# A hybrid encoder block: tapered slot groups, PE's sums added ahead of the last dot product, and a final norm shared by three engines

**Profiler page.** One profiled execution on the slowest core, in us unless ns is written; L12 is line 12 of the kernel. 1 busy time (PEld: TensorE's weight loads), 2 busy tenths in 40 slices (PEclk: granted clock), 3 DMA queues, 4 the chain that ended last, 5 costly groups with the idle time before them and its releaser, 6 DMA issues.

```text
span 629.2 us, 5078 instructions; the slowest of 8 cores (621.1 to 629.2 us)
## 1 busy us (share of the span) xinstructions
PE 486.6 (77%) x1624; PEld 284.6 (45%) x1624; DVE 387.4 (62%) x816; ACT 194.2 (31%) x473; POOL 200.4 (32%) x150
## 2 busy tenths in 40 slices
PE   0899989698999725996798597768578588756874
PEld 0688777587865602453345244325234233322331
DVE  4987588987963784383663665556457339434344
ACT  3638736133421213113311513311421323112113
POOL 1333560821000352442242153334143253433300
PEclk9899999888999857787687699779788897988788
DMA  8776434000997499999999999999999999999980
GB/s 262 234 242 227 151 101 167 1 33 2 299 328 276 145 312 333 349 340 347 334 324 338 343 345 338 336 332 342 341 344 347 324 337 336 346 341 344 324 335 33
DMA packets 26122, 171.99 MB, mean 273 GB/s; under 512 B 3312, under 2 KB 4720, under 8 KB 8048
## 3 DMA queue, kind: packets, MB, share of 16 engines
q0 software_dynamic: 18432, 134.23, 62.4%
q1 hardware_dynamic: 7664, 37.44, 18.1%
HBM read 171.13 MB, written 0.52 MB: 273 GB/s over the span
## 4 chain that ended last, share of the span: by engine, by line
PE 32%; DMA 25%; ACT 5%; issue 4%; DVE 2%; POOL 1%; DVEq 0%; POOLq 0%; ACTq 0%
PE ps L1279 26%; DMA wout<-peer_uv,e_rows 15%; DMA vring<-peer_uv,e_rows 10%; PE ps L1241 4%; ACT e_wts L1214 2%; PE ps L1256 1%; ACT e_diag L1221 1%; DVE e_junk L1145 1%; ACT L1191 1%; ACT e_acts L1209 1%; POOL uring L991 0%; PE ps L1249 0%; POOL wout L991 0%; ACT e_ss L1186 0%; ACT e_junk L1171 0%
## 5 line engine op out<-in xcount | busy, mean ns | idle before, releaser
L1279 PE MATMUL ps<-wb,e_diag 128*128 128x512 f32 x168 | 94.8, 719 | 48.0 <-ACT e_diag L1221 48.0
L1279 PE MATMUL ps<-wout,e_diag 128*128 128x512 f32 x160 | 90.4, 722 | 27.6 <-ACT e_diag L1221 27.6
L1279 PEld LDWEIGHTS ps<-wb,e_diag 128*128 128x128 f32 x168 | 37.9, 231 | 100.7 <-ACT e_diag L1221 53.6
L1279 PE MATMUL ps<-uring,e_diag 128*128 128x512 f32 x88 | 56.1, 796 | 29.3 <-ACT e_diag L1221 29.3
L1145 DVE SCALAR_TENSOR_TENSOR e_junk<-wb,e_h 128x1024 f32<-128x1024 f32 x42 | 51.1, 1225 | 42.7 <-DMA wb<-peer_uv,e_rows 42.0
L1145 DVE SCALAR_TENSOR_TENSOR e_junk<-wout,e_h 128x1024 f32<-128x1024 f32 x42 | 51.0, 1224 | 39.0 <-DMA wout<-peer_uv,e_rows 38.8
L991 POOL DMA_INDIRECT wb<-peer_uv,e_rows x41 | 44.5, 1085 | 84.1 <-PE ps L1279 78.1
L1279 PEld LDWEIGHTS ps<-wout,e_diag 128*128 128x128 f32 x160 | 36.4, 232 | 77.0 <-issue 45.1
L991 POOL DMA_INDIRECT wout<-peer_uv,e_rows x42 | 46.0, 1095 | 74.4 <-PE ps L1279 71.7
L1209 ACT ACTIVATE e_acts<-e_dots 128x4 f32<-128x4 f32 x32 | 6.6, 207 | 183.6 <-DVE e_junk L1145 183.6
L1279 PEld LDWEIGHTS ps<-uring,e_diag 128*128 128x128 f32 x88 | 21.7, 256 | 60.2 <-ACT e_diag L1221 33.7
(11 more groups left out here) (250 smaller groups left out, 805.5 us busy)
## 6 DMA issues: line engine op xcount, KB each, us to landing
wout<-w_out SPq DMA_DIRECT2D x1, 4096.0 KB, 16.7
wa<-w_query SPq DMA_DIRECT2D x2, 2048.0 KB, 13.8
m_xraw<-xT SPq DMA_DIRECT2D x7, 512.0 KB, 10.0
m_xst<-x SPq DMA_DIRECT2D x7, 512.0 KB, 4.3
wa<-w_z SPq DMA_DIRECT2D x2, 1024.0 KB, 10.9
wa<-w_i SPq DMA_DIRECT2D x2, 1024.0 KB, 16.8
wb<-w_swq SPq DMA_DIRECT2D x1, 2048.0 KB, 12.9
wb<-w_q SPq DMA_DIRECT2D x1, 2048.0 KB, 16.3
```

Of the source, the lines that this page charges most:

```text
L1279: done = mm(bank(B_Y + half), diag[:, slot % DIAGS], vr[slot % RING][:, HALVES[half]], start=(slot == 0), stop=(slot == ON_PE - 1))
```

**Old kernel.**

| what | us |
|---|---|
| median of three runs (631.69 to 634.56) | 631.84 |
| the profiled execution | 630.99 |
| its span, slowest cores (2 and 7) | 629.2 |
| its other cores | 621.1 to 628.2 |

**Computes.**

```python
def _peer(h, wq, subkeys, u, v):            # h: rmsnorm of x, [T, 1024]
    q = (h @ wq).reshape(T, 8, 256)         # 8 heads
...
    sc, ci = lax.top_k(cand, 16)            # 16 experts a head, of 16384
    idx = e1 * PEER_NKEYS + e2
    gates = softmax(sc)
...
        act = gelu(einsum('td,thkd->thk', xb, u[ib]))
        a = act * gb
        return einsum('thk,thkd->td', a, v[ib])

def reference(x, ...):
        x = x + mixed @ w_out[l]            # recurrence and window attention
        x = x + _peer(_rmsnorm(x, norm2_g[l]), ...)
    return _rmsnorm(x, final_norm_g)        # x * rsqrt(mean(x^2) + eps) * g
```

**Patch.**

- ScalarE's groups are no longer all of four: the last eight slots go as 2, 2, 1, 1, 1, 1 (TAPER). Each group of those with slots that VectorE adds (126 and 127) signals its weight on its own. TensorE's code and the gathers are as before.
- VectorE adds TensorE's two sums to x between the dot of slot 126 and that of slot 127. Slot 126 is then added whole, slot 127 in two halves, each signalled (`xf`).
- GpSimd, after its last gather, multiplies each half of x by the final norm's weights into `h2` (`xgf`).
- ScalarE squares half 0, VectorE squares half 1. When the root is there, ScalarE scales half 0 of `h2` (`fin0`), VectorE half 1 (`fin1`).
- `inverse_root` on one column takes three steps instead of four: the first two become one instruction.

```diff
 def inverse_root(nc, s, r, x, tmp):
-    s.step(nc.vector.tensor_tensor(tmp, r, r, ALU.mult))
-    s.step(nc.vector.tensor_tensor(tmp, tmp, x, ALU.mult))
+    if r.shape[1] == 1:
+        s.step(nc.vector.scalar_tensor_tensor(tmp, r, r, x, ALU.mult, ALU.mult))
+    else:
...
         RING, DIAGS, SET = 12, 8, 4
+        TAPER = (2, 2, 1, 1, 1, 1)
         ON_PE = NHK - 2
+        sizes = [SET] * ((NHK - sum(TAPER)) // SET) + list(TAPER)
+        GROUPS = [slice(sum(sizes[:n]), sum(sizes[:n + 1])) for n in range(len(sizes))]
...
             for half in range(2):
-                sp.wait_ge(S["fin"], half + 1)
+                sp.wait_ge(S[f"fin{half}"], 1)
                 sp.dma_start(a["out"][:, HALVES[half]], h2[:, HALVES[half]]).then_inc(out_sem, 16)
...
                 gather(s)
+            pool.wait_ge(gf_in, 16)
+            for half, cs in enumerate(HALVES):
+                pool.wait_ge(S["xf"], half + 1)
+                nc.gpsimd.tensor_tensor(h2[:, cs], xown[:, cs], grow[:, cs], ALU.mult).then_inc(S["xgf"], 1)
...
             for slot in range(NHK):
                 h, k = divmod(slot, TOPK)
+                if slot == NHK - 1:
+                    for half in range(2):
+                        add_to_x(S["y"], half)
...
             dve.wait_ge(S["wts"], 1)
-            for slot in range(ON_PE, NHK):
-                s.step(v.scalar_tensor_tensor(xown[:], vr[slot % RING], wts[:, slot:slot + 1], xown[:], ALU.mult, ALU.add))
-            for half in range(2):
-                add_to_x(S["y"], half)
+            dve.wait_ge(S["x1"], 4)
+            s.step(v.scalar_tensor_tensor(xown[:], vr[ON_PE % RING], wts[:, ON_PE:ON_PE + 1], xown[:], ALU.mult, ALU.add))
+            dve.wait_ge(S["wts"], 2)
+            for cs in HALVES:
+                v.scalar_tensor_tensor(xown[:, cs], vr[(NHK - 1) % RING][:, cs], wts[:, NHK - 1:NHK], xown[:, cs],
+                                       ALU.mult, ALU.add).then_inc(S["xf"], 1)
+            dve.wait_ge(S["xf"], 2)
+            s.step(v.scalar_tensor_tensor(junk[:, 0, HALVES[1]], xown[:, HALVES[1]], 1.0, xown[:, HALVES[1]], ALU.mult, ALU.mult,
+                                          accum_out=sumsq[:, 1, 1:2]))
             root = inverse_norm(1)
-            dve.wait_ge(gf_in, 16)
-            for cs in HALVES:
-                v.scalar_tensor_tensor(h2[:, cs], xown[:, cs], root, grow[:, cs], ALU.mult, ALU.mult).then_inc(S["fin"], 1)
+            dve.sem_inc(S["root"], 1)
+            dve.wait_ge(S["xgf"], 2)
+            v.tensor_scalar(h2[:, HALVES[1]], h2[:, HALVES[1]], root, None, ALU.mult).then_inc(S["fin1"], 1)
...
+            def last_squares():
+                act.wait_ge(S["xf"], 1)
+                f(junk[:, 1, HALVES[0]], xown[:, HALVES[0]], ACT.Square, accum_out=sumsq[:, 1, 0:1]).then_inc(S["ss"], 1)
+                rough_root(1)
+                act.wait_ge(S["root"], 1)
+                act.wait_ge(S["xgf"], 1)
+                f(h2[:, HALVES[0]], h2[:, HALVES[0]], ACT.Copy, scale=stat[:, 3, 1:2]).then_inc(S["fin0"], 1)
```

More of the change, by code:

```diff
@@ L104, in inverse_root @@
 def inverse_root(nc, s, r, x, tmp):
-    s.step(nc.vector.tensor_tensor(tmp, r, r, ALU.mult))
-    s.step(nc.vector.tensor_tensor(tmp, tmp, x, ALU.mult))
+    if r.shape[1] == 1:
+        s.step(nc.vector.scalar_tensor_tensor(tmp, r, r, x, ALU.mult, ALU.mult))
+    else:
+        s.step(nc.vector.tensor_tensor(tmp, r, r, ALU.mult))
+        s.step(nc.vector.tensor_tensor(tmp, tmp, x, ALU.mult))
     s.step(nc.vector.tensor_scalar(tmp, tmp, -0.5, 1.5, ALU.mult, ALU.add))
@@ L962, in experts @@
         uv_in = [sem(f"uv_in{n}") for n in range(RING)]
-        names = "out_ps x1 ss ms rs h2 xT_ps hT q_ps qT s_ps ss_sb sx gx rows gates dot diag wts vd y fin".split()
+        names = "out_ps x1 ss ms rs h2 xT_ps hT q_ps qT s_ps ss_sb sx gx rows gates dot diag wts vd y xf xgf root fin0 fin1".split()
         S = {n: sem(n) for n in names}
@@ L1016, in inverse_norm @@
                 total, mean, root, tmp = (stat[:, k, n:n + 1] for k in range(1, 5))
-                dve.wait_ge(S["ss"], 2 * n + 2)
+                dve.wait_ge(S["ss"], 2 + n)
                 s.step(v.tensor_tensor(total, sumsq[:, n, 0:1], sumsq[:, n, 1:2], ALU.add))
@@ L1164, in _, with rough_root @@
             f = nc.scalar.activation
[L1166 to L1171, removed]
+            def rough_root(n):
                 act.wait_ge(S["ms"], n + 1)
@@ L1174, in squares, with first_squares @@
                 f(stat[:, 3, n:n + 1], stat[:, 3, n:n + 1], ACT.Exp, scale=-0.5).then_inc(S["rs"], 1)
+            def first_squares():
+                for half, cs in enumerate(HALVES):
+                    act.wait_ge(S["x1"], half + 1)
+                    f(junk[:, 0, cs], xown[:, cs], ACT.Square, accum_out=sumsq[:, 0, half:half + 1]).then_inc(S["ss"], 1)
+                rough_root(0)
+            def last_squares():
[5 more added lines that the diff above has]
+                f(h2[:, HALVES[0]], h2[:, HALVES[0]], ACT.Copy, scale=stat[:, 3, 1:2]).then_inc(S["fin0"], 1)
             def queries(h):
@@ L1191, in exps @@
                 f(gates[:, h, :], gates[:, h, :], ACT.Exp).then_inc(S["gx"], 1)
-            squares(0)
+            first_squares()
             for h in range(2):
@@ L1197, in _ @@
             exps(0)
-            for n in range(NHK // SET):
-                h, part = divmod(n, TOPK // SET)
-                if part == 0 and h + 2 < PH:
+            for at in GROUPS:
+                h, k = divmod(at.start, TOPK)
+                if k == 0 and h + 2 < PH:
                     queries(h + 2)
-                if part == 1 and h + 2 < PH:
+                if k == SET and h + 2 < PH:
                     scores(h + 2)
-                if part == 1 and h + 1 < PH:
+                if k == SET and h + 1 < PH:
                     exps(h + 1)
-                at = slice(n * SET, (n + 1) * SET)
-                act.wait_ge(S["dot"], (n + 1) * SET)
+                act.wait_ge(S["dot"], at.stop)
                 s.step(f(acts[:, at], dots[:, at], ACT.Gelu))
-                if part == 0:
+                if k == 0:
                     act.wait_ge(S["gates"], h + 1)
-                for slot in range(n * SET, (n + 1) * SET):
+                for slot in range(at.start, at.stop):
                     k = slot % TOPK
@@ L1215, in _ @@
                 s.until(done)
-                if (n + 1) * SET > ON_PE:
+                if at.stop > ON_PE:
                     act.sem_inc(S["wts"], 1)
-                for slot in range(n * SET, min((n + 1) * SET, ON_PE)):
+                for slot in range(at.start, min(at.stop, ON_PE)):
                     if slot >= DIAGS:
@@ L1222, in _ @@
             nc.scalar.preload_act_table_set("natural_log_exp_and_others")
-            squares(1)
+            last_squares()
         @block.tensor
```

**Estimate beforehand.** Gathers bound the kernel up to the last landing at 615.2 us, then a serial tail of some 14 us. The second issue moves from 626.53 to 625.1, 1.4 gained: 630.99 - 1.4 = 629.6 us, range 627.2 to 631.5.

**After the run.** About level: a run takes 0.46% less time than it did.

| | before | the change |
|---|---|---|
| median, 7 runs each | 631.84 us (630.86 to 634.56) | 629.26 us (628.46 to 630.76) |
| profiled execution's slowest core | 629.2 | 628.9 (core 1) |

The ratio is 0.9954, with a 95% interval from 0.9936 to 0.9972: faster by 0.46%, between 1.8 and 4.0 us. The forecast was 629.6. Some executions of any of these kernels fall into a slower state, in which the cores of one die show a lower granted clock; all ratios here are of executions outside it.

The account below looks back on a forecast made before the run.

Parts of the forecast that it names:

- The taper can't touch the landing, and its worth lies in the tail: Gathers: slot 127's waits for slot 115, and slots up to 119 keep groups of four, so only the tail changes.
- Two kinds of cores become one: TensorE's last group leaves the tail: core 2 gains 1.4 us, core 7, with its 5.40 group, 3.1; median gain 2.2.
- The last dot 0.25 later: VectorE's adds of TensorE's sums, 1.48 ahead of slot 127's dot, start it at 615.5 instead of 615.25: cost 0.25 us.
- The lock, 2.3: Final norm: GpSimd's products and VectorE instructions with two SBUF inputs exclude each other, in order of arrival; cost 2.3 us.
- The rest of the tail: Behind VectorE's total: mean, root in three steps (0.58), scaling of half 0 by ScalarE (0.63), second issue at 625.1.
- the forecast's own yardstick: End of the tail: the start of the output's second issue, 626.53 before and 625.1 forecast on core 2.
- TensorE's sums in time: Ahead of VectorE's adds: TensorE works slots 120 to 125 without a pause; the sum's first half is there at 613.9.
- The rival that named a slower kernel: TensorE's sums late, holding the last dot: chance 0.10, half slight (631.4), half slower; 636.9 with slots 122 to 125 slow.
- The table load: ScalarE behind the last dot: its load of 1.28 from 617.2 ends at 618.5, ahead of slot 127's first half (618.78).
- The signs: Trace marks in the tail: last dot 0.25 after landing, square near 1.9, total near 1.2, second issue 9.9 after landing.
- no lock: Rival for the final norm, chance 0.14: GpSimd doesn't hold VectorE; square 0.75, total 0.16, issue 7.6 after landing, 627.2 us.
- the adds: VectorE adding TensorE's two half sums to x ahead of the last dot: 1.48, making that dot 0.25 later.

Follow-up runs that it names:

- taper_only: The kernel before with the taper of the last groups (2, 2, 1, 1, 1, 1) alone; sums, squares and final norm as before: ratio 0.9941 to before.
- gp_half: The change with GpSimd multiplying half 0 alone, ScalarE squaring both halves, VectorE multiplying half 1 by root and weights: ratio 0.9956 to before.
- pairs: The change with a shorter taper, groups 4, 2, 2 at the end: the execution ended at 637.72 us, mean tail 20.14.
- best: gp_half with x added by TensorE to its own sums and slot 126 split around the last dot: median 628.17 us, ratio 0.9962 to before.

**Why the prediction was right, point by point.**

- **The taper can't touch the landing, and its worth lies in the tail.** Held. Slot 126's dot starts at 608.9 in the mean over cores in before's one profile and at 609.6 to 610.1 in the three of the change; the gathers' end moves by more than that between kernels with the same gathers (607.9 to 610.6), so no gain or loss ahead of the tail can be told.
- **Two kinds of cores become one.** Held: tails of 16.2 to 19.2 became 14.4 to 14.6, and taper_only shows the same. The forecast put 1.4 on core 2's kind and 3.1 on core 7's; it was 1.7 to 1.9 for the three short cores (16.2 to 16.4 against 14.5) and 3.3 to 4.7 for the five long ones (17.8 to 19.2). The two longest have more in them than the 5.40 of core 7's last group: core 5's last gather landed 0.5 later behind slot 126's, and core 6's last group took 6.71. The mean tail lost 3.0; the median time fell by 2.6, where 2.2 was forecast.
- **The last dot 0.25 later.** This step missed: it costs nothing. The dots stand 2.47 to 2.54 apart; before it was 2.48 or 2.49 on six cores. The two adds show 1.41 from 615.52 on, and the last dot starts 1.33 behind the first one's start, before their last result is out; the dot of 126 likewise gives way 1.15 after its start. The sum laid whole durations end to end (1.23 + 1.48), where VectorE's operations overlap by 0.08 each.
- **The lock, 2.3.** The mechanism held on each core: square 1.63, total 1.09; without GpSimd's products both go back to 0.69 and 0.16, and beside its fill the square does. The term was mis-sized: it is 0.94 + 0.93 = 1.87. GpSimd's product does take 1.12 (gp_half), near the 1.15 used, but VectorE is let in some 0.15 ahead of its end: the first product ends at 621.85, and the square, which ends at 622.39 and needs 0.69, went on at 621.70. The earlier trace rows had it: GpSimd's row ends at 49.30, VectorE goes on at 49.15. The forecast read the 49.15 and then chained with the whole duration.
- **The rest of the tail.** Three steps of the root 0.62 (forecast 0.58: the joined step takes 0.22, not 0.16), ScalarE's scaling 0.72 (0.63). Small misses the other way, 0.13 together. In sum the second issue ends 12.18 after slot 126's dot on core 1, 14.10 on core 2 before: 1.92 gained, where the sum had 1.4. By its start, the forecast's own yardstick, it is 2.0, because the issue itself takes 0.43 where it took 0.35.
- **TensorE's sums in time.** Held: no core waits for them, and slots 124 and 125 run at the full rate on all eight. The rival that named a slower kernel did not come; `pairs` shows that larger groups bring such a tail (637.7), though there by a group that comes late as well as by the clock.
- **The table load.** It was put 0.3 ahead of the first square and is 0.07 ahead. It cost nothing here, and became the bound in `best`.
- **The signs.** The last dot was to start 0.25 after its landing; it doesn't. The square was to take near 1.9 and the total near 1.2; they take 1.63 and 1.09. The second issue was to come 9.9 behind the last landing; on core 1 it comes 9.3 behind the last dot's start (626.11 - 616.85), where before it was 11.3. These three lie between the forecast's sign and the sign of no lock, and nearer to the forecast's.
- **How near the number came is partly luck.** Two terms, the adds and the lock, were too dear by 0.25 and 0.43, and two small ones too cheap by 0.13, so the 1.4 should have been 1.9 or 2.0, and the sum 629.0 or 629.1. That lies 0.2 to 0.3 below the measured 629.26, the forecast 0.34 above it, and the interval of the gain, 1.8 to 4.0, can't tell the two apart. The sum also starts from one execution that lay 0.85 below the median. What bears the mechanism out is the rows, not the hit.

What the forecast did not see: it priced the parts together and so never said that the shared norm is a loss in itself. Taken apart: taper 3.3, sums ahead of the last dot with slot 127 in halves and the shorter root 1.5 (14.22 to 12.68), GpSimd's and ScalarE's share of the last product -1.8. How much of the 1.5 is the root's saved step was not run by itself; the rows give 0.77 before and 0.62 after for those steps, so 0.15.

**What to carry to other kernels.**

Taper the last groups of a pipeline whose consumer is on the path: here it took out both the wait for a group of four and the second kind of cores, those with the long tail. Before giving GpSimd a piece of a serial tail, list VectorE's operations with two SBUF inputs that lie beside it, statistics of one column too: each waits for the piece. And where differences are below what the time can tell, find a stretch of the trace that is the same on every core; here one profile gave a mean tail to 0.1, where the intervals of twelve runs each left 2.4 to 5.8 us open. Such a stretch says what an edit does to the stretch, and the time of the kernel still has to be shown by itself.

**What the runs showed of the hardware.**

- A VectorE addition of 128x1 stood still for 0.93 beside a GpSimd product of 128x512, a square of 128x512 for 0.94: VectorE's small operation waited as long as its large one. GpSimd's fill of the same size, which reads nothing, held nobody up.
- GpSimd lets VectorE in 0.15 before the end of its own row (49.15 against 49.30 in the mixer before, 621.70 against 621.85 in the change, 618.23 against 618.38 in gp_half). Whether the row shows GpSimd's end late or VectorE goes on early, these rows can't tell.
- Groups of one slot with gaps of 0.41 ahead (core 7 of the change) and 0.77 (core 1 of best) kept TensorE at the full rate, 1.98 for four matmuls; a group of four after 3.29 idle began at the low one, 6.72 for eight. The gap just ahead doesn't decide alone: before, core 7's last group, after 1.89 idle, took 5.40, and core 0's, after 3.36, ran at the full rate:

```profile
610.35 3.70 PE L1279 MATMUL ps<-uring,e_diag 128*128 128x512 f32 x8 [3.36 <-ACT e_diag L1221]
```
